# A depthwise convolution's diagonal matrices: all made by ScalarE in a ring of 24

## The diff under test

All 93 diagonals are made by ACT, with one semaphore instead of two. The ring holds 24 in place of 16. ACT makes the first 24 in one go, where it made 8 before (ahead of the second half's roundings and its sigmoid), and the others inside its loop over the taps. GpSimd's loop is gone.

```diff
-DIAGS = 16
+DIAGS = 24
...
-        diag_a, diag_p, diag_used, conv_out = (sem(n) for n in ("diag_a", "diag_p", "diag_used", "conv_out"))
+        diag_done, diag_used, conv_out = (sem(n) for n in ("diag_done", "diag_used", "conv_out"))
...
-                    pe.wait_ge(diag_p if n % 2 else diag_a, n // 2 + 1)
+                    pe.wait_ge(diag_done, n + 1)
...
-                nc.scalar.activation(diag[:, n % DIAGS, :], ident[:, :], ACT.Copy, scale=cols[:, k, t:t + 1]).then_inc(diag_a, 1)
+                nc.scalar.activation(diag[:, n % DIAGS, :], ident[:, :], ACT.Copy, scale=cols[:, k, t:t + 1]).then_inc(diag_done, 1)
...
-                    for n in range(0, DIAGS, 2):
+                    for n in range(DIAGS):
                         diag_out(n)
...
-                if n % 2 == 0 and n >= DIAGS:
+                if n >= DIAGS:
                     diag_out(n)
...
-            pool.wait_ge(consts_in, 16)
-            pool.wait_ge(cols_in, 16)
-            for n, (k, t) in enumerate(PE_TAPS):
-                if n % 2:
-                    if n >= DIAGS:
-                        pool.wait_ge(diag_used, n - DIAGS + 1)
-                    nc.gpsimd.tensor_scalar(diag[:, n % DIAGS, :], ident[:, :], cols[:, k, t:t + 1], None, ALU.mult).then_inc(diag_p, 1)
```

## What the kernel has to compute

```python
def conv_module(x, norm_g, w_in, b_in, dw_w, dw_b, ln_g, ln_b, w_out, b_out):
    h = rmsnorm(x, norm_g)
    u = h @ w_in + b_in
    a, gate = jnp.split(u, 2, axis=-1)
    u = a * jax.nn.sigmoid(gate)
    u = lax.conv_general_dilated(u, dw_w[:, None, :], window_strides=(1,),
                                 padding=[(CONV_WIDTH - 1, 0)],
                                 dimension_numbers=('NWC', 'WIO', 'NWC'),
                                 feature_group_count=D_MODEL) + dw_b   # CONV_WIDTH = 31
    u = jax.nn.silu(layernorm(u, ln_g, ln_b))
    return u @ w_out + b_out
```

## The kernel as it stood

| what | before |
|---|---|
| median of 3 runs | 1693.18 us (1691.8 to 1693.83) |
| profiled execution | 1693.5 us, span 1691.7 us |
| PE / DVE / ACT / POOL busy in the span | 95% / 74% / 63% / 6% |
| stretch 76.0 to 89.5 us: PE / DVE / ACT / POOL busy | 6.47 / 13.50 / 5.59 / 13.43 us |
| stretch 89.5 to 124.0 us: PE / DVE / ACT / POOL busy | 34.50 / 29.04 / 12.80 / 30.67 us |
| stretch 124.0 to 132.0 us: PE busy, granted clock | 6.24 us, 0.79 |
| granted clock, 86 to 88, 88 to 94, 96 to 98 us | 0.82, then 0.50 to 94 us, 1.00 at 96 us |
| POOL's diagonals (46): shortest, median, longest | 597, 842, 13357 ns |

### Profiler output for the unedited kernel

How to read it: one execution, slowest core, us unless ns; L and a number is a source line. 1 busy time by engine, 2 the same in 40 slices (tenths; PEclk the granted TensorE clock), 3 DMA queues, 4 the chain that set the end, 5 groups by cost and what they waited for, 6 DMA issues and landing times.

```text
span 1691.7 us, 20600 instructions
## 1 busy us (share of the span) xinstructions
PE 1612.0 (95%) x7664; PEld 1337.9 (79%) x7664; DVE 1247.5 (74%) x1063; ACT 1071.8 (63%) x959; POOL 95.9 (6%) x125
## 2 busy tenths in 40 slices
PE   8989999999879987899999999999999999999995
PEld 5778999878658875788888888888888888888884
DVE  4986555466545644488898799898898898997996
ACT  5436444455544544477777777777877777777773
POOL 1280000000000000170000000000000000000000
PEclk9999999999889998899999999999999999999997
DMA  7203656546454532389999999999999999999996
GB/s 280 83 1 103 208 191 235 202 160 227 168 204 152 198 119 78 116 317 398 379 383 389 359 388 380 375 379 382 378 384 375 362 389 362 380 390 369 383 377 231
DMA packets 67477, 475.05 MB, mean 281 GB/s; under 512 B 5474, under 2 KB 5986, under 8 KB 15843
## 3 DMA queue, kind: packets, MB, share of 16 engines
q1 hardware_dynamic: 63362, 465.23, 72.5%
q10 hardware_dynamic: 2914, 4.96, 0.8%
q0 software_dynamic: 1152, 4.19, 0.7%
HBM read 467.03 MB, written 15.73 MB: 285 GB/s over the span
## 4 chain that ended last, share of the span: by engine, by line
PE 83%; DVE 6%; DMA 4%; ACT 3%; issue 2%; POOL 1%; ACTq 0%; POOLq 0%; DVEq 0%; SPq 0%
PE acc L818 16%; PE acc L813 15%; PE acc L814 15%; PE acc L506 9%; PE acc L511 9%; PE acc L507 9%; PE tb L495 5%; DVE sb_w_lo L1313 3%; DMA sb_raw<-in_gate_up 2%; PE acc L555 2%; PE tb L743 2%; ACT sb_w_hi L880 1%; PE acc L719 1%; DVE sb_conv_t L1397 1%; DMA sb_raw<-in_down 1%
## 5 line engine op out<-in xcount | busy, mean ns | idle before, releaser
L1313 DVE TENSOR_TENSOR sb_w_lo<-sb_raw,sb_w_hi 128x2048 fp32r<-128x2048 f32 (+2 forms) x434 | 957.6, 2233 | 285.2 <-ACT sb_w_hi L880 282.9
L880 ACT CAST sb_w_hi<-sb_raw 128x2048 fp32r<-128x2048 f32 (+2 forms) x434 | 801.6, 1867 | 304.7 <-PE acc L511 128.1
L813 PE MATMUL acc<-sb_w_hi,sb_xs_hi 128*128 128x512 f32 x896 | 354.6, 396 | 2.6 <-DVE sb_xs_lo L1616 2.5
L814 PE MATMUL acc<-sb_w_hi,sb_xs_lo 128*128 128x512 f32 x896 | 349.7, 390 | 0.0
L506 PE MATMUL acc<-sb_w_hi,sb_xt_hi 128*128 128x512 f32 (+1 forms) x672 | 247.7, 370 | 3.1 <-issue 1.8
L507 PE MATMUL acc<-sb_w_hi,sb_xt_lo 128*128 128x512 f32 (+1 forms) x672 | 245.3, 367 | 0.0
L818 PE MATMUL acc<-sb_w_lo,sb_xs_hi 128*128 128x512 f32 x896 | 241.8, 392 | 1.7 <-DVE sb_w_lo L1313 1.7
L818 PEld LDWEIGHTS acc<-sb_w_lo,sb_xs_hi 128*128 128x128 f32 x896 | 166.8, 188 | 41.6 <-DVE sb_w_lo L1313 7.3
L813 PEld LDWEIGHTS acc<-sb_w_hi,sb_xs_hi 128*128 128x128 f32 x896 | 168.3, 188 | 39.4 <-ACT sb_w_hi L880 2.9
L814 PEld LDWEIGHTS acc<-sb_w_hi,sb_xs_lo 128*128 128x128 f32 x896 | 168.5, 188 | 33.7
L813 PE MATMUL acc<-sb_w_hi,sb_aet_hi 128*128 128x512 f32 x448 | 175.2, 391 | 0.0
(11 more groups left out here) (199 smaller groups left out, 1170.7 us busy)
## 6 DMA issues: line engine op xcount, KB each, us to landing
sb_raw<-in_gate_up SPq DMA_DIRECT2D x113, 2048.0 KB, 9.6
sb_raw<-in_down SPq DMA_DIRECT2D x56, 2048.0 KB, 9.8
sb_raw<-in_fixed SPq DMA_DIRECT2D x31, 2048.0 KB, 7.6
sb_raw<-in_fixed SPq DMA_DIRECT2D x16, 1376.0 KB, 6.0
sb_bias_t<-in_bias SPq DMA_DIRECT2D x16, 384.0 KB, 3.6
sb_x_slot<-x_slots SPq DMA_DIRECT2D x8, 512.0 KB, 10.2
y_slots<-sb_y_e ACTq DMA_DIRECT2D x8, 512.0 KB, 8.3
sb_raw<-in_fixed SPq DMA_DIRECT2D x2, 1024.0 KB, 8.2
```

The costliest lines, as they stand in the source:

```text
L813: nc.tensor.matmul(o, xh[:, k0 + kk, :], wh[:, kk, col], start=first and kk == 0, stop=False)
L814: nc.tensor.matmul(o, xl[:, k0 + kk, :], wh[:, kk, col], start=False, stop=False)
L880: nc.scalar.copy(w_hi[:, slab.ring, 0:n], raw[:, slab.raw, 0:n]).then_inc(hi_done, 1)
L1313: V.tensor_tensor(w_lo[:, slab.ring, 0:n], raw[:, slab.raw, 0:n], w_hi[:, slab.ring, 0:n].bitcast(f32), ALU.subtract).then_inc(lo_done, 1)
```

## Timing with the edit

The edit hardly moved the run time (-0.37%).

| | before | after |
|---|---|---|
| median | 1692.96 us (1691.80 to 1693.93, 6 runs) | 1686.49 us (1684.65 to 1689.40, 6 runs) |
| profiled execution, span | 1693.5, 1691.7 us | 1686.79, 1685.0 us |
| ratio after / before | | 0.9963, 95% interval 0.9951 to 0.9976 |

The change takes 6.5 us off. Repeated later on one chip in five rounds, it was 1686.75 us against 1694.47, ratio 0.9956 (0.9941 to 0.9972).

What follows compares the result with a forecast made beforehand. TensorE's wait for one GpSimd diagonal bounded the convolution; afterwards VectorE would. Of 9.5 us saved about 6.4 count, perhaps 0.8 more, less 0 to 2 for the clock: about 6.2 us, giving 1687.0 us, range 1684.8 to 1689.6.

Steps and rivals of the forecast that it cites:

- ScalarE's capacity: Convolution: ScalarE makes a diagonal in 0.31 us, TensorE uses one per 0.43; first 24 take 7.4 us, sigmoid stays.
- strongest way to a slower kernel: Convolution: 69 ScalarE diagonals at 0.46 plus 0.40 us take 60 us, total about 1705 us; chance of slower 0.02.
- TensorE's 9.5 us: Convolution taps: 7 us of idle and 2.5 us of lowered clock go, so they end near 114.4 us.
- The cap by VectorE: Convolution's end: VectorE, busy to 118.5 us, ends last, so the end moves by only about 6.4 us.
- 0.8 us more: Convolution: possible extra gain, 60 VectorE multiply-adds falling from 0.413 to 0.398 us each without GpSimd beside them.
- The clock given back: Output product: TensorE idles longer before it and its clock may be low into it, 0 to 2 us back.
- The gain arrives whole: Behind the convolution: everything is chained to its end, so the gain should arrive whole, about 6.2 us.

Runs made afterwards that it cites:

- wait two back: Kernel before, each multiply-add of VectorE's three-chunk loop waiting for the one two before it instead of three: 1694.75 us, ratio to before 1.0005.

## Afterwards

### Why the prediction was right

**The cause.** The kernel before lost its time because TensorE waited 7.03 us for one diagonal of GpSimd, an instruction of 13.4 us where the median is 0.84. With all diagonals made by ScalarE, TensorE's taps ended at 114.5 us instead of 123.8, and the time went from 1692.96 to 1686.49 us. In the convolution it is the wait and not GpSimd's work: with that work put back into a tile that nobody reads, the 13.4 us instruction came back and TensorE didn't wait, and the convolution's end, counted from the gate's transposes (where TensorE transposes the second half of its input), came after 44.0 us, against 50.5 in the kernel before and 43.0 in the kernel after. So 6.5 of the 7.5 us there are the wait. Over the whole kernel the share is less sure. With 24 slots the unread work made it 1688.78 us, where it took 1686.75 without and the kernel before 1694.47 on the same chip. With 16 slots it made it 1692.16 us, 3.1 us under the kernel before beside it, where 16 slots without that work were 9.1 us under theirs, on another chip. In both traces with the unread work TensorE lost up to 2.7 us more behind the convolution, at a granted clock of 0.72 to 0.77 where the kernel after had 0.96 and 1.00, and what brings that on stays open. The deeper ring is not the cause: 24 slots with GpSimd still making its diagonals took 1690.69 us, with 3.58 us of idle left on TensorE, and 16 slots with ScalarE alone 1685.25 us, both beside 1694.39 for the kernel before.

**Why the instruction was long.** The prediction took the 13.4 us from the trace and named no reason. GpSimd is held while the multiply-adds of VectorE's first loop, over three chunks, follow each other at 0.398 us, each 0.48 us long so that they overlap; the long instruction ends 0.8 us after the last of them. When 36 of them were made to wait for the one before (0.52 us apart), GpSimd made three diagonals in 2.3 us and TensorE waited for none. The Trainium skill, page "SBUF — State Buffer", section "Who interferes with whom", says that a VectorE instruction with two SBUF inputs and a GpSimd instruction that reads SBUF exclude each other, the later one standing still until the first has finished. The trace agrees in kind (the multiply-adds read two tensors from SBUF), but here one GpSimd instruction stood still through more than thirty of VectorE's, not one, and beside the second loop, over two chunks, it took only 0.84 us.

**ScalarE's capacity.** Expected: 0.31 us a diagonal against TensorE's 0.43, the first 24 in 7.4 us, no late sigmoid. Measured: 0.30 us, 7.14 us, and 3.47 us of idle ahead of the sigmoid. The forecast's strongest way to a slower kernel, 0.86 us a diagonal and 1705 us in all, didn't come about: 30 diagonals in a row took 9.17 us, as the wait of 0.46 us before had shown TensorE's pace only.

**TensorE's 9.5 us.** Expected: 7 us of idle and 2.5 us of lowered clock go, taps end at 114.4 us. Measured: both are gone, and the taps end at 114.5 us, 9.3 us earlier (9.5 counted from the gate's transposes).

**The cap by VectorE.** Expected: of the 9.5 us only 6.4 count, as VectorE is busy until 118.5 us. That was right in kind: with a 2.2 us slab moved out of its way, the last statistics and the product behind them came 2.3 us earlier (2.1 counted from the gate's transposes). The size was somewhat too small. The prediction named 0.8 us more as possible, from multiply-adds that run faster without GpSimd. It came: the 60 of them took 23.86 instead of 24.76 us, and the statistics started 7.2 us earlier, not 6.4.

**The clock given back.** Expected: 0 to 2 us, from TensorE's longer idle ahead of the output product. The idle did grow, from 1.76 to 3.82 us, and the product's first matmul took 0.62 us instead of 0.47. Of the 7.20 us at the product's start 7.06 were left at the first residual, where the product is added to its input (136.60 against 143.66 us): 0.14 us. The prediction doesn't say how it weighed these two small terms; 6.4, all of the 0.8 and the middle of 0 to 2 make its 6.2 us. Then the miss is the clock's term, 1 us expected and 0.14 measured. The 6.2 us stand beside 7.1 us between the two profiled executions and 6.5 us between the medians. That the median came within 0.5 us of the forecast 1687.0 is in part luck, as the kernel after's runs lie up to 4.8 us apart.

**"The gain arrives whole".** It did up to 455 us (7.04 us). Behind that the two executions drift apart and together by 2 us: the attention's first part took 67.3 instead of 69.2 us at a clock of 0.87 instead of 0.83, and the experts took 2.1 us more (705.60 to 1675.31 us against 714.78 to 1682.41). The prediction had no term for this, and it evened out in this pair of executions. It isn't tied to the change: a second profiled execution of the kernel after took 69.26 us for that part of the attention, and began its convolution's second half 4.1 us earlier (70.58 against 74.70 us).

### What to carry to other kernels

Look for a single instruction far above its group's median on an engine that is nearly idle: an average of 6% busy hid a 13.4 us hold that stopped the busiest engine for 7 us. Small work that TensorE waits for was better placed on ScalarE than on GpSimd here, where VectorE ran a long unbroken series of instructions that read two tensors from SBUF; not every such series holds GpSimd, so look at its longest instruction beside each. Whether ScalarE can carry the work is one count from the trace, 0.30 us to make a diagonal against 0.43 us to use it. And when such a wait goes, ask which engine arrives next: of 9.5 us taken off TensorE, VectorE let through 7.2.

### What the runs showed of the hardware

- One GpSimd instruction lasted 13.36 us, held by VectorE instructions of 0.48 us each, in every kernel where both ran without gaps (13357 to 13366 ns), and at most 2.7 us where part of the loop had gaps. Beside the two-chunk loop of the same instruction GpSimd kept working, 0.84 us a diagonal, and the multiply-adds went from 0.398 to 0.413 us. Giving the three-chunk loop the two-chunk loop's wait changed nothing, so what makes the difference is open.
- A short idle of TensorE costs clock in some executions and not in others. Near 373 us the kernel after has 1.83 us of idle and keeps 1.00; the kernel with GpSimd's unread work and 16 slots has the same idle up to 376.5 us and goes to 0.75. Kernel after and kernel with unread work, windows view with the columns as above:

```profile
370.00:375.00 5.00, 3.17 (x19) 2.55 (x18) 5.00 (x8) 4.58 (x10) 0.00 (x0) 1.00 0.32 95
375.00:380.00 5.00, 5.00 (x23) 4.13 (x23) 4.10 (x9) 2.38 (x4) 0.00 (x0) 1.00 0.95 393
```

```profile
375.00:380.00 5.00, 3.53 (x10) 2.84 (x11) 4.65 (x12) 2.14 (x5) 0.00 (x0) 0.75 0.83 282
380.00:385.00 5.00, 5.00 (x21) 4.04 (x20) 3.45 (x3) 3.59 (x4) 0.00 (x0) 0.91 0.34 141
```

In the second, eight matmuls behind the idle start 0.43 us apart instead of 0.23, which costs 1.6 us. From the first residual to the attention's table load seven of the ten profiled executions take 311.8 us and three take 313.5: both with unread work, and the one with gaps between VectorE's multiply-adds. GpSimd worked in those three, but also in three of the seven (the kernel before, its ring of 24, and its wait two back), so what decides it is open.
